# Values of 16 tokens as plain fp32 products in column strips instead of products of rounded parts

## The diff under test

The few tokens' columns are no longer split: VectorE adds their parts again into `few_x` (16 columns for each use), and TensorE multiplies them with the raw weights in plain fp32. Every block of 128 weight columns gets its own strip of 32 columns of the array, by the partition (32 d) at which its result starts. In the retention four blocks of 128 columns of one k fill four strips; in the attention two blocks of an even k and two of an odd k do, and two engines add even and odd. The rows are then used where they lie, as products of 16 rows that start at partition 32 j or 32 d. The raw weights have to stay until these products are done, and the few rows of a pair are formed ahead of its tiles instead of behind them.

```diff
--- few rows beside the tiles (TensorE)
-            def few_rows(out, k, w):
-
-                low = lambda: mm(out[0:M], xm[:, k, 0:M], w[1], False, False)
-                if k == KD - 1:
-                    low()
-                m = mm(out[0:48], xm[:, k, :], w[0], k == 0, k == KD - 1)
-                return m if k == KD - 1 else low()
+            def few_rows(out, k, a, w, start, stop):
+
+                for d in range(w.shape[-1] // P):
+                    m = mm(out[32 * d:32 * d + M, 0:P], few_x[:, k, a * M:a * M + M], w[:, d * P:d * P + P], start, stop)
+                return m
...
             def wide(keys):
...
                     w = (w_hi[(b + i) % RING], w_lo[(b + i) % RING])
+                    raw = w_raw[(b + i) % RING]
+                    pe.wait_ge(s_fewx, 2)
+                    wait_raw(pe, b + i)
+                    for kk in range(2):
+                        m = few_rows(sl[2], 2 * i + kk, 1, raw[:, kk * 512:kk * 512 + 512], (i, kk) == (0, 0), (i, kk) == (3, 1))
+                    m.then_inc(s_rawd, 1)
                     for kk in range(2):
...
-                        pe.wait_ge(s_xm, 6)
-                        m = few_rows(sl[2][:, 0:512], k, (w[0][:, ww], w[1][:, ww]))
                     m.then_inc(s_used, 1)
--- attention values, in unit()
                 if n == NQ:
-                    pe.wait_ge(s_xm, 3)
-                    m = few_rows(slot(key)[:, 0:256], k, (w_hi[b % RING][:, a], w_lo[b % RING][:, a]))
-                    if k % 4 == 3:
-                        m.then_inc(s_used, 1)
+                    pe.wait_ge(s_fewx, 1)
+                    wait_raw(pe, b)
+                    for odd in range(2):
+                        a = slice((k + odd) % 4 * 256, (k + odd) % 4 * 256 + 256)
+                        m = few_rows(slot(key)[64 * odd:64 * odd + 64], k + odd, 0, w_raw[b % RING][:, a], k == 0, k == KD - 2)
+                    if k % 4 == 2:
+                        m.then_inc(s_rawd, 1)
                     return
--- the products that use the few rows
-                    mm(ps[:, 0:P], avm[pair % 2][:, j * P:j * P + P], At[i][:, 0:P], True, False)
+                    mm(ps[:, 0:P], avm[pair % 2][32 * j:32 * j + M, :], At[i][32 * j:32 * j + M, 0:P], True, False)
...
-                        pe.wait_ge(s_last, hd + 2)
-                    m = mm(ps[:, T - M:T], rvm_parts[0:96, d * P:d * P + P], rstm_parts[0:96, 0:M], False, True)
+                        pe.wait_ge(s_last, hd + 1)
+                    m = mm(ps[:, T - M:T], rvm[32 * d:32 * d + M, :], rstm[32 * d:32 * d + M, 0:M], False, True)
--- the order of a pair's value results
-    return [((name, g, j), 1) for j in range(2) for name in ("ak", "aq")] + [(("av", g, 0), 0), (("av", g, 1), 2)]
+    return [((name, g, j), 1) for j in range(2) for name in ("ak", "aq")] + [(("av", g, 1), 0), (("av", g, 0), 2)]
--- weights may be overwritten (DMA queue)
                     sp.wait_ge(s_lo, LO_PIECES * (whole(before) + 1))
+                    if before in RAW_USED:
+                        sp.wait_ge(s_rawd, RAW_USED[before])
--- ScalarE
-            def pack(at):
-
-                for c, part in ((0, x2_hi), (16, x2_hi), (32, x2_lo)):
-                    nc.scalar.activation(xm[:, :, c:c + 16], part[:, :, at:at + 16], ACT.Copy).then_inc(s_xm, 1)
...
-                    A.sig(nc.scalar.activation(avm[g % 2][0:M, :], slot(key)[32:32 + M, 0:2 * P], ACT.Copy), s_avm, g + 1)
+                    A.sig(nc.scalar.activation(avm[g % 2][0:64, :], slot(key)[64:128, 0:P], ACT.Copy), s_avm, g + 1)
...
-                    A.own(nc.scalar.activation(At[i][0:M, 0:P], slot(key)[0:M, 0:P], ACT.Copy))
+                    A.own(nc.scalar.activation(At[i][32 * i:32 * i + M, 0:P], slot(key)[0:M, 0:P], ACT.Copy))
...
-                        A.sig(nc.scalar.activation(rvm_parts[32:32 + M, :], rvm[0:M, :], ACT.Copy), s_rvmhi, 2 * hd + 1)
-                        A.sig(nc.scalar.activation(rvm_parts[0:M, :], rvm[0:M, :], ACT.Copy), s_rvmhi, 2 * hd + 2)
--- VectorE
+            for a, at in enumerate((0, T)):
+                V.sig(nc.vector.tensor_tensor(few_x[:, :, a * M:a * M + M], x2_hi[:, :, at:at + M].bitcast(F32),
+                                              x2_lo[:, :, at:at + M].bitcast(F32), ALU.add), s_fewx, a + 1)
...
-                    V.sig(nc.vector.tensor_tensor(avm[g % 2][0:M, :], slot(key)[0:M, 0:2 * P], avm[g % 2][0:M, :], ALU.add), *evac_at(key))
+                    V.sig(nc.vector.tensor_tensor(avm[g % 2][0:64, :], slot(key)[0:64, 0:P], avm[g % 2][0:64, :], ALU.add), *evac_at(key))
...
-                V.own(nc.vector.tensor_copy(rstm_parts[0:M, :], rstm[0:M, :]))
-                V.own(nc.vector.tensor_copy(rstm_parts[64:64 + M, :], rstm[0:M, :]))
-                V.sync()
-                V.own(nc.vector.tensor_tensor(rstm_parts[32:32 + M, :], rstm[0:M, :], rstm_parts[0:M, :].bitcast(F32), ALU.subtract))
+                for d in (1, 2, 3):
+                    ins = nc.vector.tensor_copy(rstm[32 * d:32 * d + M, :], rstm[0:M, :])
+                    V.own(ins) if d < 3 else V.sig(ins, s_last, hd + 1)
```

More of the change, by code:

```diff
@@ L402, in projection_units @@
         if key[0] == "av":
-            units += [(key, n, k, 1) for n in (range(NQ) if key[2] == 0 else [NQ]) for k in range(KD)]
+            units += [(key, n, k, 1) for n in range(NQ) for k in range(KD)] if key[2] == 0 else \
+                [(key, NQ, k, 1) for k in range(0, KD, 2)]
         else:
@@ L512 @@
 READY = {}
-_b = _g = _s = _u = 0
+_b = _g = _s = _u = _r = 0
 for _key, _n in RESULTS:
@@ L519 @@
     _u += _n
-    if _n:
+    if (_key[0], _key[-1]) in (("av", 1), ("rv", 2)):
+        _r += 2 if _key[0] == "av" else 4
+        READY[_key] = ("raw", _r)
+    elif _n:
         READY[_key] = ("used", _u)
@@ L532 @@
 FFN_FIRST = {i: BLOCK["pa", i, 0] for i in (1, 2)}
+RAW_BLOCKS = [BLOCK["av", g, 1] + i for g in range(ATT_H // 2) for i in range(2)] + \
+    [BLOCK["rv", hd, 2] + i for hd in range(RET_H) for i in range(4)]
+RAW_USED = {b: n + 1 for n, b in enumerate(RAW_BLOCKS)}
 FFN_BLOCKS = 2 * len(JOBS)
@@ L738, in build @@
             ga = ya[:GATES_KEPT] + [buffer[:, 0:T] for buffer in (*xt, rs[GATE_RS])]
-            xm = mb("few_tokens", [P, KD, 48], F32R)
+            few_x = mb("few_tokens", [P, KD, 2 * M])
             with ExitStack() as att:
@@ L745, in build @@
                 ak = [mb(f"ak{i}", [P, 2, TT], F32, att) for i in range(2)]
-                avm = [mb(f"av_meta{i}", [P, 2 * P], F32, att) for i in range(2)]
+                avm = [mb(f"av_meta{i}", [P, P], F32, att) for i in range(2)]
                 bias = [mb(f"bias{n}", [P, M + (n + 1) * P], F32, att) for n in range(NQ)]
@@ L775, in build @@
             dec = mb("dec", [P, TT])
-            rvm_parts = mb("last_value_parts", [P, T], F32R)
-            rstm_parts = mb("last_score_parts", [P, M], F32R)
         s_small = sem("small_loaded")
@@ L843, in build @@
         s_avm = sem("meta_values_low")
[L844 to L848, removed]
+        s_last = sem("last_scores_spread")
+        s_fewx = sem("few_tokens_summed")
+        s_rawd = sem("w_raw_rows_used")
         s_gate = sem("gate_used")
@@ L862, in build @@
         s_out = sem("out_stored")
-        rv_lo, rvm = y_lo, const[:, CAUSAL:N_KEPT]
+        rv_lo, rvm = y_lo, const[:, CAUSAL:CAUSAL + P]
         rst_lo = y_hi[:].rearrange("p a c -> p (a c)")
@@ L913, in wait_result @@
             kind, value = READY[key]
-            eng.wait_ge({"used": s_used, "summed": s_sqd, "result": s_res}[kind], value)
+            eng.wait_ge({"used": s_used, "summed": s_sqd, "result": s_res, "raw": s_rawd}[kind], value)
         def evac_at(key):
@@ L1459, in projected @@
                 elif key == ("av", g, 1):
-                    act.wait_ge(s_zero, 1)
                     wait_result(act, key)
-                    A.sig(nc.scalar.activation(avm[g % 2][0:M, :], slot(key)[32:32 + M, 0:2 * P], ACT.Copy), s_avm, g + 1)
+                    A.sig(nc.scalar.activation(avm[g % 2][0:64, :], slot(key)[64:128, 0:P], ACT.Copy), s_avm, g + 1)
                 else:
@@ L1478, in _ @@
                                            ACT.Relu), *evac_at(key))
-                if s == 3:
-                    act.wait_ge(s_xlo, made["x"])
-                    pack(0)
                 for key, blocks in done_beside(s):
@@ L1516, in _ @@
             act.sem_inc(s_sigm, 1)
-            act.wait_ge(s_used, whole(BLOCK[("av", ATT_H // 2 - 1, 1)]) + 2)
-            pack(T)
             for j in range(KD):
@@ L1548, in _ @@
                                                slot(("rv", hd, i))[:, :], ACT.Copy), s_rvhi, 2 * hd + i + 1)
-                A.sig(nc.scalar.activation(rvm[0:M, :], slot(("rv", hd, 2))[32:32 + M, 0:T], ACT.Copy), s_rvm, hd + 1)
+                wait_result(act, ("rv", hd, 2))
+                A.sig(nc.scalar.activation(rvm, slot(("rv", hd, 2))[:, 0:P], ACT.Copy), *evac_at(("rv", hd, 2)))
                 for j in range(2):
@@ L1556, in _ @@
```

(27 more changed lines are left out.)

## The computation

```python
proj = u @ w_in                      # u: 528 x 1024
rq, rk, rv, rg, aq, ak, av, ... = jnp.split(proj, offs, axis=-1)
# attention, head by head: p is 512 x (16 meta + 512 keys)
out = p[..., :N_META] @ v_meta + p[..., N_META:] @ v_sel
# retention, head by head: rv is 528 x 512
state0 = einsum('bhkd,bhke->bhde', km * zeta_m[..., None], vm)
...
y = inner + cross
```

## Where the time went without the edit

| what | value |
|---|---|
| time, median of 3 runs | 1926.51 us (1926.51 to 1926.6) |
| span of the profiled execution, first to last instruction | 1924.2 us |
| TensorE busy | 1905.3 us, 99%, 11974 records |
| TensorE in the chain of waits | 92% |
| VectorE, ScalarE, GpSimd busy | 61%, 51%, 53% |
| granted TensorE clock, mean | 0.998 of 2.4 GHz |
| one record of a plain product of 512 columns | 0.59 us mean, 0.39 us for a rounded one |
| DMA | mean 87 GB/s |

### Its profile

The page is one execution under the profiler, slowest core; times in us unless marked ns, Lnnn a source line. Parts: engine busy times, 40 slices in busy tenths (PEclk is TensorE's granted clock), DMA queues, the critical chain, the costliest instruction groups (busy, mean ns, idle before and its releaser), DMA issues.

```text
span 1924.2 us, 31665 instructions
## 1 busy us (share of the span) xinstructions
PE 1905.3 (99%) x11974; PEld 1677.7 (87%) x11974; DVE 1182.2 (61%) x2140; ACT 988.1 (51%) x1746; POOL 1016.6 (53%) x1100
## 2 busy tenths in 40 slices
PE   9999999999999999999999999999999999999998
PEld 6788777899999998789998888888888789999996
DVE  7845776877777757985442353334334367777765
ACT  5634454667676656434443252333334357767663
POOL 6432212588487475553333444454444568858554
PEclk9999999999999999999999999999999999999999
DMA  5221111222333333222221312232222222323332
GB/s 198 88 66 45 45 34 34 75 90 89 112 108 102 107 121 107 73 96 67 67 66 52 119 55 94 77 98 83 83 77 77 88 99 80 118 89 121 104 106 88
DMA packets 49653, 168.36 MB, mean 87 GB/s; under 512 B 6368, under 2 KB 8544, under 8 KB 49504
## 3 DMA queue, kind: packets, MB, share of 16 engines
q1 hardware_dynamic: 46576, 160.85, 25.1%
q10 hardware_dynamic: 2928, 5.51, 0.8%
HBM read 164.24 MB, written 2.10 MB: 86 GB/s over the span
## 4 chain that ended last, share of the span: by engine, by line
PE 92%; DVE 6%; ACT 1%; issue 1%; DMA 0%; POOL 0%; DVEq 0%; ACTq 0%
PE slot L2502 90%; DVE qkv L1726 1%; DVE x_lo L2266 0%; PE slot L2971 0%; DVE xt L2258 0%; DVE x_lo L1972 0%; PE slot L2687 0%; DVE qkv L1723 0%; DVE xt L2005 0%; PE slot L2652 0%; DVE slot L1720 0%; DMA small<-small_in 0%; DVE square L2023 0%; DVE h L2000 0%; DVE xt L1679 0%
## 5 line engine op out<-in xcount | busy, mean ns | idle before, releaser
L3049 POOL TENSOR_TENSOR w_lo<-w_raw,w_hi 128x256 fp32r<-128x256 f32 x744 | 600.1, 841 | 717.0 <-ACT w_hi L985 709.5
L2502 PE MATMUL slot<-x_hi,w_hi 128*128 128x264 f32 (+2 forms) x1384 | 469.4, 339 | 1.1 <-DVE x_lo L2266 0.7
L2502 PE MATMUL slot<-x_hi,w_lo 128*128 128x264 f32 (+2 forms) x1384 | 456.8, 330 | 0.0
L2502 PE MATMUL slot<-x_lo,w_hi 128*128 128x264 f32 (+2 forms) x1384 | 455.9, 329 | 0.0
L3055 POOL TENSOR_TENSOR w_lo<-w_raw,w_hi 128x512 fp32r<-128x512 f32 x168 | 218.4, 1311 | 151.8 <-ACT w_hi L1060 149.4
L2502 PEld LDWEIGHTS slot<-x_hi,w_hi 128*128 128x128 f32 x1384 | 260.3, 188 | 34.2 <-issue 7.6
L2502 PEld LDWEIGHTS slot<-x_lo,w_hi 128*128 128x128 f32 x1384 | 260.2, 188 | 25.2
L2502 PEld LDWEIGHTS slot<-x_hi,w_lo 128*128 128x128 f32 x1384 | 260.5, 188 | 24.0 <-issue 1.4
L985 ACT ACTIVATE w_hi<-w_raw 128x1024 fp32r<-128x1024 f32 x189 | 197.3, 1052 | 142.9 <-PE slot L2502 135.5
L2046 DVE TENSOR_TENSOR w_lo<-slot,w_hi 128x512 fp32r<-128x512 f32 x224 | 154.0, 688 | 95.2 <-ACT w_hi L1060 88.8
L2502 PE MATMUL slot<-x_sums_hi,w_hi 128*128 128x264 f32 (+1 forms) x640 | 180.7, 282 | 1.2 <-issue 1.2
(11 more groups left out here) (411 smaller groups left out, 4194.4 us busy)
## 6 DMA issues: line engine op xcount, KB each, us to landing
w_raw<-weights SPq DMA_DIRECT2D x301, 512.0 KB, 3.2
h<-x_t ACTq DMA_DIRECT2D x4, 512.0 KB, 6.7
dec<-decays ACTq DMA_DIRECT2D x4, 264.0 KB, 3.1
const<-consts SPq DMA_DIRECT2D x1, 576.0 KB, 6.6
at_rot<-rotations ACTq DMA_DIRECT2D x1, 528.0 KB, 4.1
ix_rot<-rotations ACTq DMA_DIRECT2D x1, 528.0 KB, 5.7
rt_rot<-rotations ACTq DMA_DIRECT2D x1, 528.0 KB, 3.6
w_raw<-weights SPq DMA_DIRECT2D x2, 256.0 KB, 4.3
```

What stands on the lines that cost most here:

```text
L2502: return nc.tensor.matmul(out, lhsT, rhs, start=start, stop=stop, skip_group_check=onto)
L3049: nc.gpsimd.tensor_tensor(w_lo[j][:, piece], w_raw[j][:, piece], w_hi[j][:, piece].bitcast(F32), ALU.subtract).then_inc(s_lo, pieces)
```

## Measured

Slower: a run takes 1.2% more time than it did.

| | before | after |
|---|---|---|
| time, median | 1926.51 us | 1950.59 us (1950.35 to 1951.07, 4 runs) |
| ratio | | 1.0125 (95% interval 1.0113 to 1.0138) |
| span of the profiled execution | 1924.2 us | 1948.8 us |

A forecast was written before the change was run, and what follows sets the result against it. TensorE was taken to bound the kernel: -22.5 + 10.2 (strips) + 9 (their drains) + 10 to 20 (16-row products) makes it 7 to 17 us slower. Predicted 1938 us, range 1918 to 1955.

The forecast's parts named there:

- The short products: Full-height products made 16 rows high in 32 attention steps and 16 retention outputs: 20 us at 0.42 each, at half 10.
- waits for nothing in the stages touched: TensorE, busy 99% of the span, has no waits where the change acts, so the forecast is a sum over TensorE.
- the gain of the strips: Rounded products removed, 22.5 us; strips added, 10.2, plus about 9 for drains: a gain of only about 3 us.
- Strips side by side: Column strips run at once, as two row halves did: 48 blocks take 10.2 us, not 41 one after another.
- The price of the strips' own drains: Strips leave the full array some 16 times in the retention, 4 to 8 in the attention: about 9 us.
- ScalarE and VectorE relieved: Work taken from ScalarE and VectorE is off the path and counts nothing.

## Afterwards

### Why the forecast had the direction and half of the size

The kernel went from 1926.51 to 1950.59 us, 24.1 us slower; the forecast was 1938. Two causes make up the loss: 48 short products on TensorE cost 17.7 us, and a new wait of TensorE, with the low clock behind it, cost 11.6 us. The forecast had the first and put the second at nothing. A third part of the change gained 5.5 us.

- **The short products: right, and the larger cause.** The change makes 48 products that use the 16 tokens' values only 16 rows high (128 rows before in the 32 of the attention, 96 in the 16 of the retention). The forecast charged 0.42 us for each way out of the full array and back, read from one 64-row pair of the trace before, 10 to 20 us in all. In the kernel before, with nothing edited but the height of the 32 attention products, the time rose by 11.9 us (0.39 us each). In the changed kernel, full height in the attention took 9.9 us off and in the retention 4.2 us. By the rows the retention products cost 0.36 us more each, 5.8 us, of which a third is that they are plain, which the forecast left out. Together 17.7 us. The Trainium skill, "TensorEngine Tiling (Array Packing)", Key Properties, says that changing the tiling mode drains TensorE. The runs agree as far as they show it: there and back costs 0.39 us for a short product of the attention, 0.24 for one of the retention and about 0.34 for a stretch of strips, and the weight loads on both sides of a short product do not start ahead of their products as they do at full height.
- **The new order of results: missed.** The step that failed is the premise of the whole sum, that TensorE "waits for nothing in the stages touched", so that no wait and no loss of clock stood in it. It was read from the old order of results and carried over to the new one. The change also forms the first pair's few rows ahead of the tiles. Their bank still holds a query projection, which VectorE, busy with the top-k, reads out only at 805 us. Before, TensorE came to that bank at 807 us, after the tiles; now it comes at 796 us and waits 9.6 us. Behind the wait it ran at a granted clock of 0.50 (1.2 GHz) for 3.9 us, another 1.8. With only that result moved to another bank, the kernel took 1939.02 us, 11.6 less, and wait and low clock were gone. With this term added the forecast would have been 1949.6 us. That it comes so close is in part luck: its other two terms were both too small, the short products by 2.7 us (17.7, where the middle of its 10 to 20 was 15) and the gain of the strips by 2.2 (5.5, where it had 3.3), and the two errors nearly cancel.
- **Strips side by side: right.** The forecast took it from two plain products in different halves of the rows. Four column strips do the same: 16 records of 0.107 us let the next product start after 0.56 us, not 1.71.
- **The price of the strips' own drains: too high.** Forecast about 9 us for leaving the full array and coming back, leaving a gain of 3. There are 20 such stretches (16 in the retention, 4 in the attention) at 0.33 to 0.35 us, 6.7 us, and the strips gain 16 x 0.18 + 4 x 0.64 = 5.5 us.
- **Sum.** -5.5 + 11.9 + 5.8 + 11.6 = 23.8 us, measured 24.1. With the bank moved and all 48 products at full height the kernel took 1923.71 us, 2.6 us under before: the strips themselves are a gain, and what came with them lost it.
- **ScalarE and VectorE relieved: worth nothing, as forecast.** Their busy time fell by 6 and 9 us while the kernel got slower, and with the bank moved and all 48 products at full height TensorE's own terms give 2.5 of the 2.6 us gained.

### What to carry to other kernels

Count the changes of shape on TensorE, not the multiplications: a product of 16 rows between products of 128 cost 0.39 us more (128 columns) and 0.24 us more (16 columns) than the same product padded with zeros, so use strips only in stretches long enough to pay about 0.34 us. When results are put in another order, ask for every one of them what its bank held last and when that was read out, above all beside an engine that works through a long list; the slack before was 0.7 us (the bank read out by 806.3 us, asked for at 807.0), and the old profile's list of waits says nothing of a slack. A long wait of TensorE also costs what its clock loses behind it: 1.8 us behind the 9.6 us here, while the granted clock stayed at 1.00 beside three waits of at most 0.4 us, in the run with the bank moved and all 48 products at full height.

### What the runs showed that was not expected

- A short product, in the attention, is dear in three places, which only add up in the rows around it: it starts 0.1 us late, the next one starts 0.2 us late, and that one lasts 0.1 us more. Its own duration (0.32 us median, 0.27 at full height) shows little of this, and all of it counts as busy (180.00 of 180 us from 860 to 1040).
- The clock fell while TensorE stood still for 9.6 us (0.94 in the stretch from 795 to 800 us, 0.50 after it), and was at full speed again some 4 us after the work went on.
- A plain product with 16 output columns, full height, costs 0.12 us more than one rounded product of parts, though both move only 16 columns: the second record is not free even when it is short.
